# Rows of the first two experts picked already transposed, and indirect DMAs that skip empty places

**Profile.** How to read it: one execution, slowest core, us unless ns; L and a number is a source line. 1 busy time by engine, 2 the same in 40 slices (tenths; PEclk the granted TensorE clock), 3 DMA queues, 4 the chain that set the end, 5 groups by cost and what they waited for, 6 DMA issues and landing times.

```text
span 1033.1 us, 14240 instructions
## 1 busy us (share of the span) xinstructions
PE 947.0 (92%) x5488; PEld 460.5 (45%) x5488; DVE 360.4 (35%) x916; ACT 212.0 (21%) x556; POOL 51.5 (5%) x75
## 2 busy tenths in 40 slices
PE   3998999996989899999999999889979898998996
PEld 3445778553333333333444446555543332333332
DVE  2108554157431112112602104783573511111115
ACT  2321654012000000001410004772021000000003
POOL 0000010100000000002000000001000000000020
PEclk9999999998999999999999999998979999999998
DMA  9964679539899999999862425196268999999993
GB/s 374 424 273 166 254 299 423 217 115 359 306 422 420 421 421 421 421 419 421 339 240 81 149 96 203 64 421 233 102 271 328 403 419 422 420 419 422 421 419 150
DMA packets 49636, 325.36 MB, mean 315 GB/s; under 512 B 6604, under 2 KB 7116, under 8 KB 20108
## 3 DMA queue, kind: packets, MB, share of 16 engines
q1 hardware_dynamic: 34400, 281.30, 67.1%
q0 software_dynamic: 10032, 34.51, 8.5%
q10 hardware_dynamic: 5120, 8.39, 2.1%
HBM read 306.29 MB, written 17.99 MB: 314 GB/s over the span
## 4 chain that ended last, share of the span: by engine, by line
PE 70%; DMA 17%; DVE 8%; issue 2%; ACT 2%; SPq 1%; POOL 0%; DVEq 0%; ACTq 0%; POOLq 0%
PE PS L633 24%; PE PS L895 14%; PE PS L945 8%; DMA work<-in_w_up_dram 6%; DMA ring<-in_w_up_dram 6%; PE PS L568 4%; PE PS L720 3%; DMA modsb<-h_scratch,idxi 3%; PE PS L687 2%; PE PS L702 2%; PE PS L600 2%; DMA ring<-y_scratch,rti 2%; PE PS L828 1%; DVE nm L1169 1%; PE PS L857 1%
## 5 line engine op out<-in xcount | busy, mean ns | idle before, releaser
L633 PE MATMUL PS<-ring,work 128*128 128x512 f32 x576 | 251.6, 593 | 1.7 <-ACT work L1824 1.6
L633 PEld LDWEIGHTS PS<-ring,work 128*128 128x128 f32 x576 | 108.0, 190 | 132.1 <-issue 128.2
L895 PE MATMUL PS<-ring,gate_bc 128*64 128x512 f32 x704 | 156.8, 595 | 4.5 <-ACT gate_bc L1849 1.4
L1507 DVE TENSOR_TENSOR gate_bc<-gate_bc,PS 128x256 f32<-128x256 f32 x36 | 15.2, 422 | 254.9 <-ACT gate_bc L1867 254.8
L895 PEld LDWEIGHTS PS<-ring,gate_bc 128*64 128x64 f32 x704 | 53.6, 137 | 93.0 <-issue 89.2
L945 PE MATMUL PS<-ring,work 128*64 128x512 f32 x384 | 87.3, 596 | 2.3 <-DVE work L1512 1.1
L1867 ACT ACTIVATE gate_bc<-PS 128x256 f32<-128x256 f32 x36 | 13.8, 383 | 294.9 <-PE PS L895 294.9
L895 PE MATMUL PS<-work,gate_bc 128*64 128x512 f32 x320 | 70.8, 594 | 0.0
L568 PE MATMUL PS<-ring,cs 128*32 128x128 f32 x1536 | 47.3, 274 | 3.3 <-ACT modsb L1718 2.6
L945 PEld LDWEIGHTS PS<-ring,work 128*64 128x64 f32 x384 | 27.2, 137 | 51.0 <-issue 50.5
L1775 ACT ACTIVATE work<-PS,nm 128x384 f32<-128x384 f32 (+1 forms) x96 | 48.1, 509 | 3.2 <-DVE nm L1169 2.9
(11 more groups left out here) (264 smaller groups left out, 892.2 us busy)
## 6 DMA issues: line engine op xcount, KB each, us to landing
ring<-in_w_mod_dram SPq DMA_DIRECT2D x24, 2048.0 KB, 12.9
ring<-in_w_gate_dram SPq DMA_DIRECT2D x44, 1024.0 KB, 22.5
ring<-in_w_up_dram SPq DMA_DIRECT2D x44, 1024.0 KB, 23.7
ring<-in_w_down_dram SPq DMA_DIRECT2D x44, 1024.0 KB, 19.3
work<-in_w_gate_dram SPq DMA_DIRECT2D x20, 1024.0 KB, 22.0
work<-in_w_up_dram SPq DMA_DIRECT2D x20, 1024.0 KB, 24.3
work<-in_w_down_dram SPq DMA_DIRECT2D x20, 1024.0 KB, 21.5
ring<-in_w_qkv_b_dram SPq DMA_DIRECT2D x6, 2048.0 KB, 14.6
```

The source lines that it names most:

```text
L633: mm = pe.matmul(PS[:, 2 * t, :], lhs[:, k, P * t:P * (t + 1)], ring[:, s, 512 * k:512 * (k + 1)], start=(k == 0), stop=(k == KC - 1))
L895: mm = pe.matmul(PS[64 * g:64 * g + 64, 4 * b + 1, :], xTx[:, k, :] if b else xTp[:, k, CAP * (e % 2):CAP * (e % 2 + 1)], w[:, 0:2, 512 * ...
```

**Old kernel.**

| | before |
|---|---|
| median of 3 runs | 1035.79 us (1032.74 to 1039.54) |
| profiled execution, its own time | 1034.91 us |
| its span | 1033.1 us |
| TensorE matmul busy | 947.0 us (92%) |
| VectorE / ScalarE / GpSimd busy | 360.4 / 212.0 / 51.5 us |
| DMA moved | 325.36 MB, mean 315 GB/s |
| chain that ended last | PE 70%, DMA 17%, DVE 8% |

**Reference program.**

```python
def grouped_moe(h, w_router, b_router, w_gate, w_up, w_down):
    t = h.reshape(b * n, d)
    s = jax.nn.sigmoid((t @ w_router + b_router).astype(jnp.float32))
    ...                                   # best group of 4 experts, then the top 2 of its 4 experts
    combine = jnp.sum(jax.nn.one_hot(top_i, N_EXPERTS) * gates[..., None], axis=1)
    for e in range(N_EXPERTS):            # 16 experts, w_gate and w_up 1024x512, w_down 512x1024, float32
        he = jax.nn.silu(t @ w_gate[e]) * (t @ w_up[e])
        out = out + combine[:, e:e + 1] * (he @ w_down[e])
    return out

for l in range(2):
    ...                                   # attention, residual
    x = x + gate * grouped_moe(modulate(rms_norm(x, g_ffn[l]), shift, scale), w_router, ..., w_down[l])
```

**Change tried.** Both turns' rows are picked at once in transposed form (`pick_first`): 24 products with tokens as the weights and the one-hot matrix of the pair as the moving side, in two banks, copied by ScalarE. The separate picks, copies and transposes (`pick_one`, `turn_one`, `take_one`, `next_rows`) are gone. The four transposes of `turn_cols(1, 3)` in layer 0 move ahead of the ranks. On VectorE `scaled_x(l, 2)` moves ahead of the logits, and `nx_ready` ahead of `order_ready`. Token numbers in the constants are lowered by 4096 and raised again after the product, so that an empty place has the index 4096; the indirect DMAs get a bound beyond which a row is not copied.

```diff
@@ -20,6 +20,7 @@
 GRID_W = 64
 CAP = 64
 XT = (2 * NT * P - 1) // CAP
+NO_ROW = 4096
 TILES = E + XT
 EPS = 1e-6
 SLOT = 4096
@@ -102,7 +103,7 @@
     c[:, C_BEFORE:C_BEFORE + 16] = np.tril(np.ones((4, 4)), -1).reshape(-1)
     c[:, C_KEY:C_KEY + E] = np.where(np.arange(E) < DEEP, 1e5 - 1e4 * np.arange(E), E - 1 - np.arange(E))
     c[:, C_RANK:C_RANK + E] = RANK_AT
-    c[:, C_TOK:C_TOK + NT] = np.arange(P)[:, None] + P * np.arange(NT)
+    c[:, C_TOK:C_TOK + NT] = np.arange(P)[:, None] + P * np.arange(NT) - NO_ROW
     return c
 
 
@@ -141,7 +142,7 @@
                      x_rows=16 * (E // 2 - 1))
         FIRST |= {f"{x}_main": E for x in ("gu", "silu", "h", "h_turned", "hT", "down")}
         FIRST |= dict(one_hot_main=E // 2, x_picked_main=E // 2 - 1, xT_main=E // 2 - 1, gu_half=E, down_half=E,
-                      pick_one=2, row_one=2, turned_one=2, xT_one=2)
+                      pick_one=2, xT_one=2)
 
         def tile_sem(name, l):
 
@@ -457,8 +458,8 @@
                 elif l == 0:
                     pool.wait_ge(S("cols_turned"), 5)
                 pool.indirect_dma_start(xrow, None, h_d,
-                                        bass.IndirectOffsetOnAxis(ap=idxi[:, pair:pair + 1], axis=0)
-                                        ).then_inc(S("x_rows"), 16)
+                                        bass.IndirectOffsetOnAxis(ap=idxi[:, pair:pair + 1], axis=0),
+                                        bounds_check=NT * P - 1, oob_is_err=False).then_inc(S("x_rows"), 16)
 
             def moe_dmas(l):
                 pool.wait_ge(*at("h_stored", l, 48))
@@ -477,8 +478,8 @@
                 for t in range(NT):
                     for k in range(2):
                         pool.indirect_dma_start(yk[k][:, t, :], None, y_d,
-                                                bass.IndirectOffsetOnAxis(ap=rti[:, NT * k + t:NT * k + t + 1], axis=0)
-                                                ).then_inc(S(f"ld_y{t}"), 16)
+                                                bass.IndirectOffsetOnAxis(ap=rti[:, NT * k + t:NT * k + t + 1], axis=0),
+                                                bounds_check=TILES * CAP - 1, oob_is_err=False).then_inc(S(f"ld_y{t}"), 16)
                 if l == 1:
                     pool.dma_start(gfin, bc(t_["g_final"])).then_inc(S("ld_gfin"), 16)
 
@@ -806,7 +807,7 @@
                 pe.matmul(PS[:, 2, 16:48], ones, R(0, 32), start=False, stop=False)
                 pe.matmul(PS[:, 2, 32:48], ones, R(0, 16), start=False, stop=True).then_inc(S("ranks"), 1)
                 for t in range(NT):
-                    mm = pe.matmul(PS[:, 3, 0:16], ones, R(16 * t, 16), start=(t == 0), stop=(t == NT - 1))
+                    mm = pe.matmul(PS[:, 4, 0:16], ones, R(16 * t, 16), start=(t == 0), stop=(t == NT - 1))
                 mm.then_inc(S("ranks"), 1)
 
             def experts(l):
@@ -818,25 +819,16 @@
                     return "more" if b else "main"
 
 
-                def pick_one(e):
-
-                    if e == 0:
-                        pe.wait_ge(*at("one_hot_main", l, 1))
-                        pe.wait_ge(*at("h_ready", l, NT))
-                    for t in range(NT):
-                        for g in range(2):
-                            mm = pe.matmul(PS[CAP * g:CAP * (g + 1), 0, :], hotp[:, t, CAP * e:CAP * (e + 1)],
-                                           hperm[:, t, 512 * g:512 * (g + 1)], start=(t == 0), stop=(t == NT - 1))
-                    mm.then_inc(S("pick_one"), 1)
-
-                def turn_one(e):
-
-                    if e == 1:
-                        pe.wait_ge(*at("idx_ready", l, 1))
-                    pe.wait_ge(*at("row_one", l, e + 1))
-                    for c in range(4):
-                        tr = pe.transpose(PS[:, 6, P * c:P * (c + 1)], ys[:, e, P * c:P * (c + 1)], ident)
-                    tr.then_inc(S("turned_one"), 1)
+                def pick_first():
+
+                    pe.wait_ge(*at("one_hot_main", l, 1))
+                    pe.wait_ge(*at("h_ready", l, NT))
+                    for k in range(KC):
+                        for t in range(NT):
+                            mm = pe.matmul(PS[:, 0 if k < 4 else 6, P * (k % 4):P * (k % 4 + 1)], hperm[:, t, P * k:P * (k + 1)],
+                                           hotp[:, t, :], start=(t == 0), stop=(t == NT - 1))
+                        if k % 4 == 3:
+                            mm.then_inc(S("pick_one"), 1)
 
                 def index_pair(pair):
 
@@ -882,10 +874,12 @@
 
                     if b:
                         pe.wait_ge(*at("xT_more", l, nth))
-                    else:
-                        pe.wait_ge(*(at("xT_one", l, e + 1) if e < 2 else at("xT_main", l, e // 2)))
+                    elif e > 1:
+                        pe.wait_ge(*at("xT_main", l, e // 2))
                     w = wE[e % DEEP]
                     for k in range(KC):
+                        if k % 4 == 0 and e == 0 and not b:
+                            pe.wait_ge(*at("xT_one", l, k // 4 + 1))
                         if k == 4 and between:
                             between()
                         if k % 4 == 0:
@@ -949,13 +943,7 @@
                             mm.then_inc(S("down_half"), 1)
                     mm.then_inc(tile_sem(f"down_{tag(b)}", l), 1)
 
-                def next_rows():
-
-                    index_pair(1)
-                    pick_one(1)
-
-                pick_one(0)
-                turn_one(0)
+                pick_first()
                 pe.wait_ge(*at("nx_ready", l, 1))
                 more = pe.alloc_register(f"pe_more{l}")
                 pe.reg_mov(more, 0)
@@ -976,11 +964,7 @@
                             pe.nop()
                     if e % 2 == 0 and 0 < e < E - 2:
                         index_pair(e // 2 + 1)
-                    gate_up(0, e, e + 1, next_rows if e == 0 else None)
-                    if e == 0:
-                        if l == 0:
-                            turn_cols(1, 3)
-                        turn_one(1)
+                    gate_up(0, e, e + 1, (lambda: index_pair(1)) if e == 0 else None)
                     if e == E - 2:
                         turn_w()
                     if e % 2 and e < E - 1:
@@ -1025,6 +1009,8 @@
                 logits(l, 2, (0,))
                 x_turn(l, 2, (1,))
                 logits(l, 2, (1,))
+                if l == 0:
+                    turn_cols(1, 3)
                 ranks(l)
                 experts(l)
 
@@ -1331,6 +1317,7 @@
                         ranks[:, 2 * NT * i:2 * NT * (i + 1)].rearrange("p (e t) -> p e t", e=2)).then_inc(S("one_hot_main"), 1)
 
             def route(l):
+                scaled_x(l, 2)
                 dve.wait_ge(*at("logits", l, NT))
                 oh = R(0, 48)
                 sg_ = R(48, 48)
@@ -1346,7 +1333,6 @@
                     ins = dve.scalar_tensor_tensor(sg_[:, E * t:E * (t + 1)], PS[:, 6, E * t:E * (t + 1)], rs[:, t:t + 1],
                                                    cbc[:, min(t, 1), :], ALU.mult, ALU.add)
                 ins.then_inc(S("lg_ready"), 1)
-                scaled_x(l, 2)
                 dve.wait_ge(*at("sig_ready", l, 1))
                 s4 = sg_.rearrange("p (g c) -> p g c", g=12)
                 four = [P, 12, 4, 4]
@@ -1379,7 +1365,7 @@
                 for k, o in enumerate((oh1, oh2)):
                     ins = dve.scalar_tensor_tensor(t3(o, 12), place4, float(k), inside, ALU.is_equal, ALU.mult)
                 dve.wait_ge(*at("ranks", l, 2))
-                link(dve.tensor_copy(cnt, PS[:, 3, 0:16]))
+                link(dve.tensor_copy(cnt, PS[:, 4, 0:16]))
 
                 sq = [P, E, E]
                 key, nxe = R(O_KEY, E), R(O_NXE, E)
@@ -1394,12 +1380,12 @@
                 link(dve.tensor_reduce(R(O_POS, E), ahead, X, ALU.add))
                 link(dve.tensor_tensor(takes, R(O_POS, E).unsqueeze(1).to_broadcast(sq),
                                        cf[:, C_RANK:C_RANK + E].unsqueeze(2).to_broadcast(sq), ALU.is_equal))
+                link(dve.tensor_tensor(ahead, takes, nxe.unsqueeze(1).to_broadcast(sq), ALU.mult))
+                link(dve.tensor_reduce(key, ahead, X, ALU.add))
+                done(dve.tensor_copy(nxi[:], key), *at("nx_ready", l, 1))
                 link(dve.tensor_tensor(ahead, takes, cf[:, C_IOTA:C_IOTA + E].unsqueeze(1).to_broadcast(sq), ALU.mult))
                 link(dve.tensor_reduce(key, ahead, X, ALU.add))
                 dve.tensor_scalar(eidi[:], key, -1.0, None, ALU.add).then_inc(S("order_ready"), 1)
-                link(dve.tensor_tensor(ahead, takes, nxe.unsqueeze(1).to_broadcast(sq), ALU.mult))
-                link(dve.tensor_reduce(key, ahead, X, ALU.add))
-                dve.tensor_copy(nxi[:], key).then_inc(S("nx_ready"), 1)
 
             def ranks_in_order(l):
 
@@ -1464,8 +1450,8 @@
 
                 link(dve.scalar_tensor_tensor(rr, jj, -float(CAP), rr, ALU.mult, ALU.add))
```

(27 more changed lines are left out.)

**Estimate beforehand.** The prediction took the experts' stage as bound by the weight stream at 421 GB/s. Layer 0's 4.5 us, layer 1's 3, bytes' 2.5 and results' gather's 1 per layer made 14.5, taken as 13: 1022.5 us, range 1014 to 1032.

**Outcome.** The edit saved 0.53% of the run time.

The kernel with the change takes 1029.87 us (median of 20 runs, 1025.61 to 1033.91) against 1035.65 us (20 runs, 1032.65 to 1039.54). The ratio is 0.9947, 95% interval 0.9935 to 0.9959: 5.8 us less by the medians, where 13 were forecast. The execution profiled after has a time of 1030.68 us and a span of 1028.9 us.

What follows compares the result with a forecast made beforehand.

Steps and rivals of the forecast that it cites:

- the first turns of layer 0: Layer 0, turns 0 and 1: 3 to 3.5 us from the dropped second pick, some 1.5 from an earlier gather; together 4.5 us.
- those of layer 1: Layer 1, first turns: second pick, copies and transposes ahead of turn 1 go, 3 us gained.
- fewer bytes for the gathered pairs: Gathers of token rows: some 30% of places empty, about 1.1 MB a layer, 2.5 us at 421 GB/s.
- shorter gathers of the results: Results' gather (16.60 us): drops the few rows of the last two turns, perhaps 1 us a layer.
- 1.5 as a reserve: Whole sum: 14.5 us taken as 13, as a hole in the weight stream may partly reappear elsewhere.
- That turn 0 starts within 0.5 us of before: First pick: some 7 us at the low starting clock, against 6.2 us for the old first rows; gains nothing.
- That turn 1 starts 3 to 3.5 us earlier in each layer: Ahead of turn 1: the second pick (2.73 us) goes, with copies and transposes of about 1 us.
- The first gathered pair of layer 0: Layer 0: its gather no longer waits for the moved transposes and lands before it is wanted, some 1.5 us more.
- That the stream of weights bounds the turns, so that bytes count at 421 GB/s: Experts' stage: bound by the weight stream, 421 GB/s from 300 to 460 us; saved bytes give 2.5 us a layer.
- That the results' gather gets about 1 us shorter per layer: Gather of results, 16.60 us: few rows of the last two turns dropped, perhaps 1 us a layer.
- The way to slower: Bounds check costs 1 us on each of 26 indirect DMAs, longer pick delays first buffers: 1045 us; slower 0.05.

**Why the forecast missed: the first turns of layer 0 gained nothing, and the saved bytes were worth less than the stream's rate.**

**The main cause.** The change made the kernel 5.8 us faster (ratio 0.9947, interval 0.9935 to 0.9959), where 13 were forecast: 4.5 us from the first turns of layer 0, 3 from those of layer 1, 5 from fewer bytes for the gathered pairs and 2 from shorter gathers of the results, less 1.5 as a reserve. Two steps failed. The first turns of layer 0 gave 0.1 us instead of 4.5: the new pick delayed turn 0 by 1.9 us, and behind it the clock fell once more, which cost 1.7 us in turn 1. And the bytes and the results' gathers gave about 2.7 us instead of 7: with the bound on the indirect DMAs alone the kernel took 1032.98 us against 1035.69 (ratio 0.9974, interval 0.9953 to 0.9995), and 7 us less would be 0.9932. Layer 1 gave 2.2 us of 3. With the new pick alone and the old indirect DMAs the kernel took 1032.63 us (0.9982, 0.9961 to 1.0004), 3.1 us less by the medians and 1.9 by the ratio, so how the 5.8 us divide is known only roughly; the two ratios multiply to 0.9956. That run keeps the moved work on VectorE and TensorE, whose own share was not measured. The measured time lies inside the stated range of 1014 to 1032 us, but by the width of that range and not because the sum held.

**That turn 0 starts within 0.5 us of before: missed in layer 0, right in layer 1.** The new pick was priced at 7 us against 6.2 for the old first rows with their copies and transposes, which already makes 0.8. Its 48 records took 8.10 us in layer 0 and 7.63 in layer 1, at a granted clock of 0.50 for the first 4 to 5.5 us: TensorE had stood idle for 3.6 us and more ahead of the ranks while VectorE worked out the routing, and the clock came back to 1.00 only inside the pick. At 0.50 a record takes about 240 ns (14 records in 3.33 us). Against the kernel before, the first gate product came 1.9 us later in layer 0 and 0.4 us later in layer 1, counted from the first product of the ranks, the routing's last products on TensorE ahead of the pick. The low clock itself was foreseen, only its price was too small, by 1.1 and 0.6 us. The old pick had it too: its first picks took 4.15 and 5.34 us where its second took 2.73 at a clock of 1.00, a loss of 4.0 us in all, and the new picks lost 4.5 us against 5.63 us each. What the low clock costs the new kernel is shown by a run of the change with products that nobody reads in that idle time: the pick fell to 5.63 us in layer 1 (clock 1.00) and 7.25 in layer 0, and the kernel took 1025.58 us, 4.3 us under the change (ratio to the kernel before 0.9906, interval 0.9872 to 0.9939). The Trainium skill says of the clock, in "TensorE: Matmul & The Clock Gate", Part 1 on the HAM clock gate, that "the default state is throttled, and activity releases the throttle"; the trace agrees, with 0.50 behind the routing and 1.00 later in the pick. The same products in the kernel before gave 0.9988 (0.9972 to 1.0004), but there the clock had fallen again by the pick, so what a full clock there would give the old kernel was not measured.

**That turn 1 starts 3 to 3.5 us earlier in each layer: right in direction, short in both layers.** The forecast took the second pick, its copies and its transposes out of the way ahead of turn 1. From the first gate product to the first down product it took 21.93 us in layer 0 and 20.72 in layer 1 before, and 19.92 and 18.19 after. In layer 1 the late start leaves 2.2 us of that. In layer 0 nothing is left: 30.83 us from the ranks to the first down product before, 30.76 after, where 4.5 us were forecast. The late start took 1.9 us, and the gate and up products of turn 1 took 8.78 us instead of 7.09, the granted clock being 0.56 to 0.58 for 4 us of it. TensorE waits there twice, 0.94 and 0.81 us, since nothing stands any more between the two turns. With a product that nobody reads in each of the two waits they took 7.03 us, the first down product came 28.48 us behind the ranks, and the kernel took 1027.69 us (ratio 0.9926, 0.9905 to 0.9946). The stream of weights agrees: over 40 us from 8 us behind the ranks it carried 347 GB/s before and 343 after in layer 0, 371 with the waits filled, and in layer 1 349 before and 371 after. Why the same two waits do this in layer 0 of four traces with the new pick, and in layer 1 of none, stays open. The first gathered pair of layer 0, whose wait was taken as another 1.5 us, was worth 1.23 us, the whole wait for it in the trace before.

**That the stream of weights bounds the turns, so that bytes count at 421 GB/s: the bytes were right, their price was too high.** 2.79 MB were left out, which the forecast priced at about 5 us for the pairs and 2 us for the results; the bound alone gave 2.7 us, at most 4.9 by its interval. In the kernel before TensorE waited for weight loads 3.8 us in all, over both layers, and no fewer bytes can give back more than that through this wait; after it is 1.5 us. A stream at 421 GB/s and a TensorE busy for 151.6 of 160 us (from 300 to 460 us of the trace before) are two limits close together, so that the one may stand behind the other; that this is why the bytes gave less is argued, not shown. That bytes count at all is shown by the change with no token rows gathered: 4.9 MB less again, 8.7 us less (ratio 0.9861, 0.9828 to 0.9895), no wait for weights left. That is more than the 1.5 us of waits for weights in the change, so these waits were no limit to what bytes can give: the waits for gathered pairs fell from 4.0 to 2.7 us as well, the clock did not fall during the second gathered pair, and 1.2 us came between the layers.

**That the results' gather gets about 1 us shorter per layer: not seen in the change.** It bore on few rows: of the 7.74 MB that the queue of the indirect DMAs moved less in the run without token rows than in the kernel before, the 14 gathers explain 7.34 (14 x 128 rows of 4 KB), so the results' twelve dropped 0.40 MB there. The fourth of them in layer 0, the one on the chain, takes 16.60 us before and 17.39 after, 16.47 with the bound alone and 17.98 with the pick alone. ScalarE's waits for results, over both layers, are 10.4 us before, 10.0 after, 8.6 with the bound alone and 10.6 with the pick alone: 0.2 us a layer in the change, though 0.9 with the bound alone.

**The way to slower**, a dearer indirect DMA: the issue of the results' gathers grew from 0.94 to 0.99 us each, six in a row; it is there, and small. **Not explained:** the clock also fell during the second gathered pair in some traces and not in others (down products of 4.56 us instead of 3.58 in layer 1 of the kernel after, none in the kernel before). This lengthens the products by up to 1.7 us at a time. It need not reach the end: in layer 1, from the first gate product to the last down products, the change took 229.83 us with it, and the change with products ahead of the pick 229.80 without it, where TensorE waited 1.3 us for weights.

**What to carry to other kernels.**

Price a new burst of products behind an idle stretch at the clock that the rows show right there, not at that of the steady part; a few products that nobody reads, put where the engine waits anyway, gave 4.3 us here on top of the change's 5.8. Before bytes are priced at the stream's rate, add up the waits for that stream on the engine that uses it: here they were 3.8 us where 2.79 MB were priced at 7. That is a warning and no limit, as 4.9 MB less gave 8.7 us where 1.5 us of these waits were left. A stretch taken away between two blocks can leave waits in its place, so read the blocks behind it again.

**What the runs showed of the hardware that was not expected.**

- An indirect DMA that copies none of its 128 rows of 4 KB still took 7.8 us (median) from issue to landing, against 9.2 with all rows, beside a stream of weights at some 420 GB/s.
- Two waits of TensorE of 0.94 and 0.81 us were followed in layer 0 by some 4 us at a lower granted clock (0.56 and 0.58 in the windows of the kernel after) in each trace with the new pick in which they weren't filled, at a cost of 1.7 us; with one product in each of them the clock stayed at 1.00. Two waits of 0.94 and 0.78 us in layer 1 of the kernel after were followed by no such fall.
- Times of one kernel tend to go with the mean granted clock: with the products ahead of the pick, the fastest run (1019.93 us) had 0.997 and the slowest (1028.65 us) 0.989.
